# Long convolutions: one of two complex spectral products moved from VectorE to GpSimd

## What was changed

The five operations on the differences' spectra (one product of 128x2048, two products, a subtraction and an addition of 128x1024 each) are issued by GpSimd. VectorE signals when `um` is ready (`um_ready`) and when it has read `hp` for the last time (`hp_free`), and waits for GpSimd's five operations (`differences`) ahead of combining both products. A new buffer `hm2` takes the two cross products.

```diff
-        half = st.sb("half", [P, 2, 2, H2])
+        half, hm2 = st.sb("half", [P, 2, 2, H2]), st.sb("hm2", [P, 2, 2, H2])
+        um_ready, hp_free, differences = (st.sem(n) for n in ("um_ready", "hp_free", "differences"))
...
                     b = last["e_free"] = t(tt(um[:, :, :, :], e[:, :, :, :], o[:, :, :, :], ALU.subtract))
                     t.wait(b)
+                    dve.sem_inc(um_ready, 1)
                     a = t(tt(o[:, :, :, :], up[:, :, :, :], hp[:, :, :, :], ALU.mult))
...
                     c0 = t(tt(o[:, :, 1, :], up[:, :, 0, :], hp[:, :, 1, :], ALU.mult))
                     t.wait(c0)
-                    b = t(tt(hp[:, :, :, :], um[:, :, :, :], hm[:, :, :, :], ALU.mult))
+                    dve.sem_inc(hp_free, 1)
                     t(tt(up[:, :, 1, :], up[:, :, 1, :], o[:, :, 1, :], ALU.add))
                     following = order.index(name) + 1
                     if following < len(order) and order[following][1] == "h_even":
                         even(order[following])
-                    t.wait(b)
-                    t(tt(um[:, :, 0, :], um[:, :, 0, :], hm[:, :, 1, :], ALU.mult))
-                    c3 = t(tt(um[:, :, 1, :], um[:, :, 1, :], hm[:, :, 0, :], ALU.mult))
-                    t.wait(b)
-                    b = t(tt(hp[:, :, 0, :], hp[:, :, 0, :], hp[:, :, 1, :], ALU.subtract))
-                    t.wait(c3)
-                    n = t(tt(um[:, :, 1, :], um[:, :, 1, :], um[:, :, 0, :], ALU.add))
-                    t.wait(b)
+                    dve.wait_ge(differences, 5 * i + 5)
+                    t.wait(t.n)
                     t(tt(o[:, :, 1, :], o[:, :, 0, :], hp[:, :, 0, :], ALU.add))
...
+            @block.gpsimd
+            def _(pool):
+                tt = pool.tensor_tensor
+                for i in range(4):
+                    t = Tally(pool, differences)
+                    t.n = 5 * i
+                    pool.wait_ge(um_ready, i + 1)
+                    own = t(tt(hm2[:, :, 0, :], um[:, :, 0, :], hm[:, :, 1, :], ALU.mult))
+                    own = t(tt(hm2[:, :, 1, :], um[:, :, 1, :], hm[:, :, 0, :], ALU.mult))
+                    pool.wait_ge(hp_free, i + 1)
+                    b = t(tt(hp[:, :, :, :], um[:, :, :, :], hm[:, :, :, :], ALU.mult))
+                    t.wait(b)
+                    t(tt(hp[:, :, 0, :], hp[:, :, 0, :], hp[:, :, 1, :], ALU.subtract))
+                    t(tt(um[:, :, 1, :], hm2[:, :, 1, :], hm2[:, :, 0, :], ALU.add))
```

## The computation

```python
def fft_long_conv(u, filt):
    seq = u.shape[1]
    u_f = jnp.fft.rfft(u, n=2 * seq, axis=1)
    h_f = jnp.fft.rfft(filt, axis=0)
    return jnp.fft.irfft(u_f * h_f[None], n=2 * seq, axis=1)[:, :seq]

def odd_mixer(...):
    ...
    z = x1 * (fft_long_conv(v, filt[:, 0]) + skip[0] * v)
    y = x2 * (fft_long_conv(z, filt[:, 1]) + skip[1] * z)
    return y.astype(x.dtype) * jax.nn.silu(gate)
```

## Where the time went without the edit

| what | before |
|---|---|
| median time (three runs) | 5653.18 us |
| the profiled execution: its own time, span of its profile | 5642.27 us, 5640.5 us |
| busy: TensorE, VectorE, GpSimd | 4921.5, 2732.4, 740.9 us |
| first convolution, 2390 to 2600 us: TensorE, VectorE, GpSimd busy | 157.35, 152.44, 0.00 us |
| second convolution, two stretches, 2700 to 2890 and 2890 to 3000 us: VectorE busy | 124.74, 68.42 us |
| granted TensorE clock, mean of the run | 0.909 |

### One profiled run, no edit

How to read it: one execution, slowest core, us unless ns; L and a number is a source line. 1 busy time by engine, 2 the same in 40 slices (tenths; PEclk the granted TensorE clock), 3 DMA queues, 4 the chain that set the end, 5 groups by cost and what they waited for, 6 DMA issues and landing times. The chain is left out here.

```text
span 5640.5 us, 89685 instructions
## 1 busy us (share of the span) xinstructions
PE 4921.5 (87%) x38718; PEld 3812.6 (68%) x38718; DVE 2732.4 (48%) x3797; ACT 1118.3 (20%) x1625; POOL 740.9 (13%) x662
## 2 busy tenths in 40 slices
PE   9996997999798997685667969997987999999999
PEld 7775887899586665443346847765754556788887
DVE  5666543444445665476664457232563324443342
ACT  2433221222320221000001321111331212110010
POOL 0001331121000462000000001011000000142230
PEclk9998998999889998797889889998886978999999
DMA  3443113111213234522314134236003003312213
GB/s 133 146 142 129 47 36 118 56 56 56 89 57 119 107 119 147 198 89 68 126 60 146 54 113 161 63 100 189 19 22 78 8 5 128 105 49 77 77 45 101
DMA packets 239598, 512.95 MB, mean 91 GB/s; under 512 B 26523, under 2 KB 111900, under 8 KB 238504
## 3 DMA queue, kind: packets, MB, share of 16 engines
q1 hardware_dynamic: 176904, 363.14, 19.9%
q0 software_dynamic: 31488, 110.53, 5.8%
q10 hardware_dynamic: 30816, 33.56, 1.7%
HBM read 353.92 MB, written 150.74 MB: 89 GB/s over the span
## 5 line engine op out<-in xcount | busy, mean ns | idle before, releaser
L4634 PE MATMUL tail_product<-tail_x_hi,tail_w_hi 128*128 128x512 f32 x832 | 329.6, 396 | 12.0 <-DVE tail_x_lo L128 11.4
L4634 PE MATMUL tail_product<-tail_x_lo,tail_w_hi 128*128 128x512 f32 x832 | 325.3, 391 | 0.0
L4634 PE MATMUL tail_product<-tail_x_hi,tail_w_lo 128*128 128x512 f32 x832 | 324.6, 390 | 0.0
L3490 PE MATMUL win_product<-kept_hn_hi,win_w_hi 128*128 128x512 f32 x560 | 228.7, 408 | 40.0 <-DVE win_w_lo L128 40.0
L1741 PE MATMUL front_product<-kept_x_hi,front_w_hi 128*128 128x512 f32 x544 | 222.9, 410 | 10.6 <-DVE kept_x_lo L128 10.4
L3490 PE MATMUL win_product<-kept_hn_lo,win_w_hi 128*128 128x512 f32 x560 | 220.0, 393 | 0.0
L3490 PE MATMUL win_product<-kept_hn_hi,win_w_lo 128*128 128x512 f32 x560 | 219.8, 393 | 0.0
L1741 PE MATMUL front_product<-kept_x_hi,front_w_lo 128*128 128x512 f32 x544 | 215.5, 396 | 0.0
L1741 PE MATMUL front_product<-kept_x_lo,front_w_hi 128*128 128x512 f32 x544 | 215.3, 396 | 0.0
L3144 PE MATMUL lc_ps<-idft,lc_zz 128*128 128x256 f32 x512 | 120.4, 400 | 90.8 <-DVE lc_zz L3022 90.8
L4634 PE MATMUL tail_product<-tail_f_hi,tail_w_hi 128*128 128x512 f32 x480 | 189.6, 395 | 0.0
(11 more groups left out here) (737 smaller groups left out, 11784.6 us busy)
## 6 DMA issues: line engine op xcount, KB each, us to landing
s_decayed<-front_ring SPq DMA_DIRECT2D x96, 256.0 KB, 3.9
tail_w<-in_w_gu SPq DMA_DIRECT2D x44, 512.0 KB, 3.2
win_w<-in_w_in SPq DMA_DIRECT2D x35, 512.0 KB
front_w<-in_even_w SPq DMA_DIRECT2D x34, 512.0 KB, 4.1
win_cq_hi_plain<-in_ada_w POOLq DMA_DIRECT2D x16, 1024.0 KB, 5.4
dn_kv<-s_qkv SPq DMA_DIRECT2D x16, 768.0 KB, 6.7
kept_held<-s_decayed SPq DMA_DIRECT2D x4, 3072.0 KB, 14.0
rk_in<-s_decayed SPq DMA_DIRECT2D x4, 3072.0 KB, 15.2
```

The lines of the kernel that those rows point to most:

```text
L3490: mm = pe.matmul(pp[:, u, h, :], l, b, start=(k == 0 and m == 0), stop=(k == depth(s) - 1 and m == 2))
L4634: mm = pe.matmul(pp[:, s % 2, h_, :], l, b, start=(k == 0 and m == 0), stop=(k == deep(s) - 1 and m == 2))
```

## Measured

The kernel now needs 0.69% more time.

The changed kernel takes 5702.43 us (median of 14 runs), the kernel before 5662.89 us beside it (14 runs): a ratio of 1.0069, interval 1.0048 to 1.0091, so slower by about 39 us. The profiled executions differ by 5676.6 - 5640.5 = 36.1 us in their spans. Executions of one kernel spread by up to 60 us, the longer ones at a lower granted TensorE clock (of the kernel before, one took 5646.49 us at 0.910 and another 5700.15 us at 0.898), while the two profiled ones are alike in it, 0.909 before and 0.908 after.

A forecast was written before the change was run, and what follows sets the result against it. VectorE's chain from um to the combination was taken as the bound: 7.0 + 14.8 + about 0.4 = 22.2 us per turn, adding 26 us per call, 52 us for both; forecast 5703 us, range 5672 to 5722 us.

The forecast's parts named there:

- That VectorE's chain sets the end: In this stage VectorE sets the pace; changes in a turn's chain from um to the combination move the end nearly one to one.
- That the engines exclude each other: VectorE's operations with two SBUF inputs wait for GpSimd's running one; only the even part can hide; chain 22.2 us.
- The size of GpSimd's part: GpSimd's five operations per turn, 6144 elements at 2.4 ns each: 14.8 us, more than half waiting for hp_free.
- The case without exclusion: If VectorE and GpSimd ran freely side by side: about 16 us per turn, the sum some 3 us.

## Review

### Why the prediction was right, and one term too large

**The cause.** The change is slower (5702.43 us against 5662.89 us) because VectorE's operations with two inputs in SBUF and GpSimd's operations do not run at the same time, and GpSimd needs about twice VectorE's time for the same work. Of a turn, 6.8 us of VectorE's work became 13.8 us on GpSimd, laid end to end with the 7.1 us that VectorE kept; only the next turn's 2.7 us even part, which reads PSUM, is hidden. The stretch from the end of the operation that writes `um` to the combination of both products grew from 16.4 us (13.8 in a call's last turn) to 20.4 us, 37.4 us over eight turns, and the profiled span grew by 36.1 us. With VectorE's five operations reading one SBUF tensor each, in the same sizes, the stretch took 15.4 us, 40.3 us less over eight turns, and the kernel 5663.64 us beside 5655.87 us for the kernel before: the exclusion accounts for some 40 us, and without it the change would have cost next to nothing.

**That VectorE's chain sets the end: right.** It was argued from the 90.8 us in which the product back waited for `zz`. The eight stretches grew by 37.4 us and the two calls as a whole by 36.7 us, so hardly anything was hidden or lost elsewhere.

**That the engines exclude each other: right.** It was read in an earlier stage from one 256-element operation of VectorE that took 1.13 us beside GpSimd and ended just behind GpSimd's, while one with an input in PSUM kept its 0.69 us. Three runs bear it out. With GpSimd started only after VectorE's five operations, a turn lost just 0.7 us (21.1 us). With one SBUF input on VectorE, both engines kept their own times (2.29 us for VectorE's 2048 elements, 2.36 us for each of GpSimd's first two products). With the two cross products alone on GpSimd, the stretch was 18.5 us, 2.1 us longer than with no work on GpSimd, where free overlap would have given 14.1 us.

The Trainium skill, "SBUF — State Buffer", section "Who interferes with whom", states that a VectorE instruction with two SBUF inputs contends with a GpSimd instruction that reads SBUF, and that one with at most one SBUF input, outside the two-port modes, does not. The traces agree on both: 4.48 us for a 2.29 us product, and 2.29 us for an operation of the same size that reads one tensor; the two-port modes are shown by no run here.

**The size of GpSimd's part: too large, the step that failed.** GpSimd's work was put at 14.8 us per turn, from 2.4 ns per element in an earlier stage, plus 0.4 us for signals; the stretch at 22.2 us, and the sum at 52 us. With GpSimd started only after VectorE's five operations, its own five take 13.8 us from the first start to the last end, 2.3 us per 1024 elements and 4.5 us per 2048, and alternating with VectorE the turn needs 0.7 us less than one engine after the other; where these 0.7 us are saved is not shown. The stretch is 20.4 us: 1.75 us less per turn than forecast, 14 us over eight, nearly all of the difference between 52 and 37 us. That the median still came out at 5702 us for the 5703 us forecast is luck: the forecast added some 50 us to a kernel before of 5653 us, and the measurement has 39.5 us on 5663 us, so two errors of some 10 us cancelled. The kernel before does not stand firm at 5663 us either; beside the experiments its median was 5655.87 us (25 runs).

The Trainium skill, "GPSIMD Engine Reference", section 3.1, gives 4497 ns for an elementwise addition of 2048 float32 on GpSimd and 2293 ns on VectorE. The traces have 4495 ns as the median of GpSimd's eight products of this size in the changed kernel, and 2.29 us for VectorE's in the kernel before.

**The case without exclusion: nearly right, and on the other side.** It was put at 16 us per turn and some 3 us slower in all. With VectorE's five operations reading one SBUF tensor each it took 15.4 us, and the eight stretches were 2.9 us shorter than before. So even with free overlap the change had next to nothing to gain: GpSimd's three last operations, 9.2 us, come after VectorE's last use of `hp`, and in a call's last turn no even part hides them.

### What to carry to other kernels

Before elementwise work goes to GpSimd to run beside VectorE, look at where VectorE's concurrent operations read: if they have two inputs in SBUF, count both engines' times in sequence (here 13.8 + 7.1 us, and 20.4 us measured), and count as hidden only what takes an input from PSUM or reads a single SBUF tensor. Then count GpSimd's own time for the piece (here twice VectorE's) from the last thing that it must wait for. A rise of VectorE's busy time after work was taken from it, here 15.9 us with 40 instructions fewer, is the sign in the profile that it waits inside its instructions.

### What the hardware showed that was not expected

The two engines alternate instruction by instruction while both have one ready: GpSimd's second product waited for VectorE's product (4.38 us for 2.33), and VectorE's subtraction for GpSimd's (3.25 us for 1.22). Neither engine kept the other out for longer than one instruction. This waiting is in the recorded duration of the instructions and not in the idle time before them: VectorE's three stretched operations lost 8.6 us per turn in this way ((4.48 - 2.29) + (3.25 - 1.22) + (5.57 - 1.22)); that is more than the 6.8 us of work taken from it. Only GpSimd's tail, 2.2 us in a turn with an even part and 4.5 us in a call's last turn, shows as VectorE's idle time.
